# A ring of three row buffers instead of four in the down projection of a Strassen-form SwiGLU block

**Profile.** How to read it: one execution, slowest core, us unless ns; L and a number is a source line. 1 busy time by engine, 2 the same in 40 slices (tenths; PEclk the granted TensorE clock), 3 DMA queues, 4 the chain that set the end, 5 groups by cost and what they waited for, 6 DMA issues and landing times.

```text
span 2287.0 us, 29900 instructions
## 1 busy us (share of the span) xinstructions
PE 2221.0 (97%) x11072; PEld 1841.4 (81%) x11072; DVE 1461.3 (64%) x2181; ACT 1002.3 (44%) x1705; POOL 484.3 (21%) x376
## 2 busy tenths in 40 slices
PE   6999999999999999989999999999999999999997
PEld 5888788878887888878888887888788888887886
DVE  5775578657865687676666766467665555554555
ACT  4554445445554554544333333345533333333344
POOL 1231223221221222142233331000232222210000
PEclk9999999999999999999999999999999999999999
DMA  4222332333233323523345656788433232326765
GB/s 120 84 83 70 106 120 86 100 102 108 82 121 97 111 65 118 187 92 124 110 152 184 226 202 224 255 266 263 161 134 111 97 111 97 111 81 216 230 221 199
DMA packets 260705, 321.80 MB, mean 141 GB/s; under 512 B 17233, under 2 KB 168785, under 8 KB 259537
## 3 DMA queue, kind: packets, MB, share of 16 engines
q1 hardware_dynamic: 258256, 311.50, 41.5%
q10 hardware_dynamic: 2304, 8.39, 0.9%
HBM read 242.76 MB, written 77.07 MB: 140 GB/s over the span
## 4 chain that ended last, share of the span: by engine, by line
PE 81%; DVE 8%; issue 4%; ACT 3%; DMA 2%; POOL 1%; SPq 1%; ACTq 0%; DVEq 0%; POOLq 0%
PE M L1120 9%; PE M L1122 9%; PE M L1121 9%; PE M L828 7%; PE M L830 7%; PE M L829 7%; PE M L1148 3%; PE M L1150 3%; PE M L1149 3%; PE X L1148 3%; PE X L1150 3%; PE X L1149 3%; PE X L1122 3%; PE X L1121 3%; PE X L1120 3%
## 5 line engine op out<-in xcount | busy, mean ns | idle before, releaser
L2051 DVE TENSOR_TENSOR ring_lo<-ring_raw,ring_hi 128x1024 fp32r<-128x1024 f32 x154 | 188.7, 1225 | 186.3 <-ACT ring_hi L1515 186.1
L1608 DVE TENSOR_TENSOR wlo<-raw,whi 128x1024 fp32r<-128x1024 f32 x120 | 161.7, 1347 | 218.4 <-ACT whi L1178 218.4
L828 PE MATMUL M<-uhi,whi 128*128 128x512 f32 x704 | 284.2, 404 | 1.7 <-DVE ulo L1630 1.5
L830 PE MATMUL M<-uhi,wlo 128*128 128x512 f32 x704 | 275.6, 392 | 0.0
L829 PE MATMUL M<-ulo,whi 128*128 128x512 f32 x704 | 275.0, 391 | 0.0
L1515 ACT ACTIVATE ring_hi<-ring_raw 128x1024 fp32r<-128x1024 f32 x154 | 162.7, 1059 | 239.3 <-DMA ring_raw<-a_scr 236.0
L1120 PE MATMUL M<-t_hi,wu_hi 128*128 128x512 f32 x616 | 240.0, 390 | 1.3 <-DVE wu_lo L1943 0.9
L1122 PE MATMUL M<-t_hi,wu_lo 128*128 128x512 f32 x616 | 240.0, 390 | 0.0
L1121 PE MATMUL M<-t_lo,wu_hi 128*128 128x512 f32 x616 | 239.6, 389 | 0.0
L1943 DVE TENSOR_TENSOR wu_lo<-fraw,wu_hi 128x512 fp32r<-128x512 f32 x132 | 128.5, 981 | 112.5 <-ACT wu_hi L1458 112.1
L1178 ACT ACTIVATE whi<-raw 128x1024 fp32r<-128x1024 f32 x120 | 126.6, 1055 | 157.0 <-PE M L830 140.7
(11 more groups left out here) (279 smaller groups left out, 5156.0 us busy)
## 6 DMA issues: line engine op xcount, KB each, us to landing
raw<-in_w_in_dram SPq DMA_DIRECT2D x88, 512.0 KB, 3.8
ring_raw<-a_scr SPq DMA_DIRECT2D x154, 256.0 KB, 3.5
fraw<-in_w_gate_dram SPq DMA_DIRECT2D x44, 512.0 KB, 4.5
fraw<-in_w_up_dram SPq DMA_DIRECT2D x44, 512.0 KB, 4.8
a_scr<-au SPq DMA_DIRECT2D x88, 256.0 KB, 2.4
ring_raw<-t_scr SPq DMA_DIRECT2D x88, 256.0 KB, 2.9
a_scr<-gq SPq DMA_DIRECT2D x66, 256.0 KB, 2.1
ring_raw<-in_w_down_dram SPq DMA_DIRECT2D x66, 256.0 KB, 3.0
```

The costliest lines, as they stand in the source:

```text
L828: mm(bank, whi[s][:, kb, :], hi, start=first, stop=False)
L830: return mm(bank, wlo[s][:, kb, :], hi, start=False, stop=last)
L1608: V.tensor_tensor(wlo[s][:, :, :], raw[s][:, :, :], whi[s][:, :, :].bitcast(F32), ALU.subtract).then_inc(s_lo[s], 1)
L2051: V.tensor_tensor(lo[:, :, :], raw_r[:, :, :], hi[:, :, :].bitcast(F32), ALU.subtract).then_inc(s_rowlo, 1)
```

**Starting point.**

| what | value |
|---|---|
| time, median of 3 (lowest, highest) | 2289.8 us (2288.59, 2290.15) |
| profiled execution: time, span | 2288.59 us, 2287.0 us |
| PE busy (matmuls) | 2221.0 us, 97% (x11072) |
| DVE busy | 1461.3 us, 64% |
| ACT busy | 1002.3 us, 44% |
| POOL busy | 484.3 us, 21% |
| DMA moved | 321.80 MB, mean 141 GB/s |
| mean granted TensorE clock | 0.994 |

**Task.**

```python
u = rmsnorm(h, ln2_g[l])
h = h + (jax.nn.silu(u @ w_gate[l]) * (u @ w_up[l])) @ w_down[l]
...
return rmsnorm(h, final_g)
```

**Change tried.**

`CRING` goes from 4 to 3: the fourth ring buffer is dropped, and the lookahead of the loads with it. The four `res0` tiles move from `os_at`, `os_at + 4K`, `dist_at`, `gu_at` to `dist_at`, `whi_at + 4K`, `wlo_at + 4K`, `gu_at`. The waits that go with the places move: the wait for the `store_s` stores from row 3 to the first residual load, the waits of ScalarE and VectorE for the output stores of the pair before (ScalarE now waits ahead of the weights of S3, for all four; VectorE in group 0 instead of 1). `load_t` is issued at the end of each group's SyncE commands instead of within them. The first two output stores of `down` are issued after the last two ring loads, the wait between the stores is dropped, and the pieces begin one row earlier.

```diff
--- before.py
+++ after.py
@@ -80,7 +80,7 @@
 OPERAND_NAMES = {"B11": B11, "B21": B21, "T2": T2, "T1": T1, "T3": T3, "B22": B22, "T4": T4}
 KH = 4
 LEAD = 3
-CRING = 4
+CRING = 3
 
 TARGET = ((0, 0), (0, 0), (0, 1), (1, 1), (1, 1), (0, 1), (1, 0))
 BEGINS = (0, 1, 3)
@@ -313,8 +313,7 @@
             return WEIGHT_LOW[o] if o < 2 else WEIGHT_UP[((PRODUCTS - 2) * g + o - 2) % 3]
 
         RING = [pair_at(f"ring{i}", o, o + 4 * K, (P, 2, T)) for i, o in enumerate((stage_at, y_at + 4 * K, snap_at))]
-        RING.append(pair_at("ring3", whi_at + 4 * K, wlo_at + 4 * K, (P, 2, T)))
-        res = [[at(f"res0{b}", (P, D), o) for b, o in enumerate((os_at, os_at + 4 * K, dist_at, gu_at))],
+        res = [[at(f"res0{b}", (P, D), o) for b, o in enumerate((dist_at, whi_at + 4 * K, wlo_at + 4 * K, gu_at))],
                [at(f"res1{b}", (P, D), kk_at + 4 * K * b) for b in range(TB)]]
         gfrow = at("gfrow", (P, D), y_at + 28 * K)
         dump = acc_last
@@ -656,8 +655,6 @@
                 elif rr == 2:
                     sp.wait_ge(s_blk, 3 * NG * (p + 1))
                     sp.wait_ge(s_u, NSB * KD)
-                elif rr == 3:
-                    sp.wait_ge(s_sst, 48 * NJ * (p + 1))
                 ring = RING[rr % CRING][2]
                 combined, k, half = WEIGHT_HALF[q]
                 if combined:
@@ -674,6 +671,7 @@
             def load_res(p, m, b, half):
                 if half == m == 0 and b == 0:
                     sp.wait_ge(s_prod, NQ * (p + 1))
+                    sp.wait_ge(s_sst, 48 * NJ * (p + 1))
                     for n in range(2):
                         sp.wait_ge(s_ast[n], 16 * NJ * (p + 1))
                     sp.wait_ge(s_ts, 16 * NJ)
@@ -742,8 +740,6 @@
                     if g % 2 == 0:
                         if 0 < g < NG - 2:
                             load_ffn(p, g + 2)
-                        if p == 0 and 0 <= g - T_LOAD < NJ:
-                            load_t(g - T_LOAD)
                     else:
                         last = j == NJ - 1
                         store_a(p, j, 0)
@@ -765,14 +759,16 @@
                     if p == 0 and g == 9:
                         store_u(NSB - 1, 0)
                         store_u(NSB - 1, 1)
+                    if p == 0 and 0 <= g - T_LOAD < NJ:
+                        load_t(g - T_LOAD)
                 if p == 0:
                     store_t(NJ - 1)
 
             def down(p):
                 pieces = {}
                 for i in range(TB * len(PIECES)):
-                    pieces[4 + i * 29 // 20] = (PIECES[i // TB], i % TB)
-                for rr in range(3, NR):
+                    pieces[CRING + i * 29 // 20] = (PIECES[i // TB], i % TB)
+                for rr in range(CRING, NR):
                     load_row(p, rr)
                     if rr in pieces:
                         what, part = pieces[rr]
@@ -788,10 +784,10 @@
                         sp.dma_start(gfrow[:, :], final_g.partition_broadcast(P)).then_inc(s_gf, 16)
                     if p + 1 < NPAIR and rr in (67, 70):
                         load_ffn(p + 1, 0, (int(rr == 70),))
-                for b in range(TB):
+                    if rr >= NR - 2:
+                        store_out(p, 0, rr - NR + 2)
+                for b in range(2, TB):
                     store_out(p, 0, b)
-                    if b == 0:
-                        sp.wait_ge(s_fo, 16 * (2 * TB * p + 1))
 
 
             sp.dma_start(g1row[:, :], ln1_g[0, :].partition_broadcast(P)).then_inc(s_g1, 16)
@@ -1447,9 +1443,7 @@
                     act.wait_ge(s_bias, NSB * STEPS)
                     act.wait_ge(s_pv, NSB * STEPS)
                     act.wait_ge(s_am, NSB * HEADS)
-                if p and qq == S2:
-                    act.wait_ge(s_fo, 16 * (2 * TB * (p - 1) + 1))
-                if p and qq == S1:
+                if p and qq == S3:
                     act.wait_ge(s_fo, 16 * TB * (2 * p - 1))
                 if o in (A11, A12, A22):
                     act.wait_ge(s_fraw[g % 2], 32 * (NJ * p + g // 2 + 1))
@@ -1958,7 +1952,7 @@
                                 dve.wait_ge(s_ast[0], 16 * j)
                             elif up:
                                 dve.wait_ge(s_hacc, NSB * KD)
-                            if p and g == 1:
+                            if p and g == 0:
                                 dve.wait_ge(s_fo, 16 * TB * (2 * p - 1))
                             V.tensor_tensor((au if up else gq)[0][:, :], y[:, :], snap[0][:, :], ALU.add).then_inc(s_blk, 1)
                             if up:
```

**Effect.** New time over old: 1.0375, so slower.

The changed kernel takes 2376.6 us (median of 4, 2371.5 to 2377.8) against 2290.0 us before: ratio 1.0375, interval 1.0357 to 1.0393, so 86.6 us slower. The profiled execution has a span of 2375.1 us against 2287.0 us, 88.1 us more.

| stage | before, us | after, us | difference |
|---|---|---|---|
| up to the first `down` (mixers, gate and up of pair 1) | 1412.8 | 1441.3 | +28.5 |
| `down` of pair 1 | 223.8 | 259.2 | +35.4 |
| gate and up of pair 2 | 420.7 | 420.7 | 0.0 |
| `down` of pair 2 and the end | 229.7 | 253.9 | +24.2 |

The account below looks back on a forecast made before the run. The prediction took TensorE as the bound in the down projection. From 2289 us it added 35 + 23 = 58 us for late ring refills, took off about 8, gave the other parts 0, and forecast 2340 us, range 2316 to 2366.

Parts of the forecast that it names:

- The direction: Whole kernel: slower, at chance 0.94, against 0.03 for faster and 0.03 for the same.
- The rate and the deadline: Down projection: 12 matmuls a row at 2.72 us a row, refill time cut from 8.16 to 5.44 us.
- the ring's part: Down stages: refills of 6.6 and 6.1 us miss 5.44 us, costing 35 + 23 = 58 us, less about 8.
- The relief from less contention: Down stages: slower rows ease DMA contention; about 8 us taken off for this and for rows that already wait.
- the strongest way to no change: Ring refill: less crowded loads land in about 2.6 us, the 5.3 us chain fits 5.44, time stays 2289 us; same: 0.03.
- The failed step: Transposed-weight load of odd groups, issued after their last stores: may hold VectorE a few microseconds, three products in hand; 0 us.

**Why the kernel is slower, and why the prediction was wrong in its size.**

The main cause, in two parts. First, with a ring of three row buffers TensorE has two rows, 5.44 us, to work through while a buffer is refilled, and the refill (two loads, the high part on ScalarE, the low part on VectorE) takes a median of 6.35 us in the first `down` stage and 6.0 in the second, 5.53 at the shortest. With four buffers kept and only the wait of each ring load moved from the row four before to the row three before, the kernel took 2342.6 us against 2290.0; with three buffers and everything of the change but the late load, 2342.8. So the shorter lead alone is worth 52.6 us, and the moved tiles, pieces, waits and output stores nothing that shows. Second, the transposed-weight load (`tw`, 1 MB of `w_down`, of which VectorE makes the combinations in `t_scr`) is issued, in the odd groups of gate and up, after that group's last stores, while VectorE's first step on it stands early in its order: VectorE waits five times, 36.5 us in all, TensorE runs dry behind it for 17.5 us, and the granted clock over the stretch falls from 1.00 to 0.96. With that move alone the kernel took 2315.2 us, 25.2 us more than before.

Point by point:

- **The direction** was forecast as slower, and it was.
- **The rate and the deadline** were right. The forecast had 12 matmuls a row, 2.72 us a row, and a lead of 8.16 us cut to 5.44: the run with the lead alone cut shows the ring's loss, 52.6 us, with nothing else changed.
- **The size of the ring's part** was near. The forecast had refills of 6.6 us in the first `down` and 6.1 in the second, 58 us less 8 for eased contention and for waits already there, 50 us; measured alone it is 52.6 and 52.7 us. The 58 were split as 35 and 23 us over the two stages, and the profiled execution of the changed kernel shows 35.4 and 24.2. The forecast spread a buffer's shortfall over the three rows of a round, and the waits bear that out: TensorE waited for 65 rows of 154 although every refill was longer than 5.44 us. A wait for one row also gives the refills of the other two buffers that time: in the second `down` the row at 2190.62 us waited 1.08 us, and the next two began without a wait at 2193.50 and 2196.22.
- **What the loss in the `down` stages is made of** (59.6 us in the profiled execution): 32.6 us are added waits as the profile counts them (47.7 less 15.1). The forecast had no term for the slower start after a wait: the wait counted as 1.08 us cost 1.39, so 0.31 us more, and for 54 more waits that is about 17 us, by my estimate. The mean granted clock fell only from 0.98 to 0.97 in the first `down` (about 3 us, an estimate) and stayed at 0.98 in the second. The few microseconds left are not divided.
- **The relief from less contention** was there. In the first `down` the DMA moved 220 GB/s instead of 255, and the median landing of the `a_scr` loads, the second load of each refill, went from 3.8 to 3.4 us; in the second from 3.3 to 3.2. The whole refill became 0.4 and 0.15 us shorter in the median, which at a third of that for each of 77 rows is about 14 us by my estimate, where 8 were taken off. So the near hit on the ring owes something to luck: too small a relief and no term for slower starts offset each other. Only the first load of a pair landed near the 2.6 us on which the strongest way to no change hung (2.6 to 2.7 from `w_down`); the second, which ends the wait, did not.
- **The failed step is the late load, priced at 0 us.** The prediction named it, said it might hold VectorE a few microseconds with three products of weights in hand, and gave it nothing. It costs 25.2 us alone and 33.9 us on top of the ring. The margin could have been worked out. In the group whose load leaves SyncE at 1228.96 us, VectorE has the fourth product's weights ready at 1228.8 us and TensorE wants the fifth's at 1234.6, so 5.7 us are in hand and not three full products. From VectorE's first step on `tw` to TensorE's start pass 1.95 us (1235.84 to 1237.79), which leaves 3.8 us for the load. The `tw` loads of the kernel before land in a median of 7.3 us (4.5 to 10.5). Issued when VectorE is already there, such a load is not covered: VectorE stood for 7.03 us and TensorE for 3.24. The Trainium skill, page "DMA: Bandwidth & Descriptors", section "Rules for kernel authors", has the rule in one line: "Issue the DMA early, do compute, wait on its semaphore late". The trace agrees: issued 10.4 us before its use the load cost nothing, and with its first use put three products later instead, the kernel won back 33.5 us.
- **The clock was left out.** After four of the five dry spells of 3.2 to 4.2 us TensorE ran 3 to 5 us of matmuls 0.43 us apart instead of 0.23, 37 matmuls in all, which is about 8 us by my estimate; after the fifth, 3.20 us long, the granted clock stayed at 1.00. These 8 us are most of the 11 us by which the stage's loss of 28.5 us exceeds its 17.5 us of waits. The Trainium skill, page "TensorE: Matmul & The Clock Gate", section "Part 1: The HAM clock gate", says that the clock has two levels, 1.2 and 2.4 GHz, and that an idle TensorE falls to the lower. The trace agrees in four of the five waits, and the spacing of 0.43 against 0.23 us fits a factor of nearly two.

What stays open: the parts measured alone sum to 25.2 + 52.7 = 77.9 us, and the change costs 86.6 us, with an interval of about 82 to 90. The two parts have intervals of 22 to 29 and 49 to 57 us, and in the profiled executions alone they come to 27.7 + 57.1 = 84.8 us against 88.1, so the parts may well add up. The stage before the first `down` loses the same with both (28.5 us) as with the late load alone (28.7 us), and the extra sits in the `down` stages (513.1 us against 504.0 to 509.7 in kernels with the same lead), whose length also varies by some microseconds from kernel to kernel. Whether the parts truly add to more was not settled.

**What to carry to other kernels.**

For a ring, set the whole serial refill (release, issue, landing, each conversion) against (buffers - 1) x the time of one row: here medians of 6.0 and 6.35 us against 5.44 us cost 53 us, while against 8.16 us only the 12 longest refills did not fit, and TensorE waited for 11 rows, 15.1 us in all. When a load moves later in the issuing engine's order, find its first user and everything that stands behind that user in its engine's order, and compare the landing time with the work in hand; a transfer that TensorE never reads can still stop it. If the issue cannot be early, move the use later: that won back the same time. Price every moved line of a diff, also those beside the headline.

**What the runs showed of the hardware that was not expected.**

Waits of TensorE cost more than the idle time in the trace. A wait counted as 1.08 us kept two matmuls 1.46 us apart that are 0.23 apart otherwise, and the row behind it took 2.88 us instead of 2.72: 1.39 us in all. And five waits of 17.5 us in all added 28.5 us to the stage; about 8 us of the rest are matmuls at the lower clock, which came after waits of 3.24, 3.50, 4.18 and 3.41 us and not after one of 3.20 us. With the traffic down from 255 to 220 GB/s, a 256 KB load landed only 0.4 us sooner in the median.
